# Two transformer blocks: four multiplications ahead of four additions where the branches are mixed

### Which function is being tuned?

```python
# first block
mixed = (jax.nn.sigmoid(gate_a) * (out_a @ w_branch_a[l])
         + jax.nn.sigmoid(gate_b) * (out_b @ w_branch_b[l]))
x = x + mixed @ w_out[l]
# second block
merged = gate_a * (y_a @ w_branch_a[layer]) + gate_b * (y_b @ w_branch_b[layer])
x = x + merged @ w_out[layer]
```

### What does the change do?

In each half of `branchB` and `branchF`, VectorE used to alternate: multiply bank 0, add, multiply bank 1, add, and so on. It now multiplies all four banks, and then does the four additions in a loop of their own. The operations, their operands, and the semaphores that they wait for and raise are the same.

```diff
                 elif name in ("branchB", "branchF"):
-                    first, second = ("gateA", "gateB") if name == "branchB" else ("gateH", "gateF")
+                    second = "gateB" if name == "branchB" else "gateF"
                     t = gate(second, j)
                     tile_taken(e, second, g, n)
                     e.tensor_tensor(t, ps[n][:, :], t, ALU.mult).then_inc(taken["d"], 1)
-                    e.wait_ge(taken["d"], taken_before(name, g, "d") + n + 1)
-                    e.tensor_tensor(t, t, gate(first, j), ALU.add).then_inc(mix_ready, 1)
...
             if name in ("branchB", "branchF"):
+                first, second = ("gateA", "gateB") if name == "branchB" else ("gateH", "gateF")
+                for n in range(4):
+                    t = gate(second, 4 * g + n)
+                    e.wait_ge(taken["d"], taken_before(name, g, "d") + n + 1)
+                    e.tensor_tensor(t, t, gate(first, 4 * g + n), ALU.add).then_inc(mix_ready, 1)
                 for n in range(4):
                     j = 4 * g + n
                     e.wait_ge(mixhi_ready, (DC if name == "branchF" else 0) + j + 1)
```

### Where does the old version spend its time?

One profiled execution on the slowest core, in us unless ns is written; L12 is line 12 of the kernel. 1 busy time (PEld: TensorE's weight loads), 2 busy tenths in 40 slices (PEclk: granted clock), 3 DMA queues, 4 the chain that ended last, 5 costly groups with the idle time before them and its releaser, 6 DMA issues.

```text
span 1654.5 us, 21926 instructions
## 1 busy us (share of the span) xinstructions
PE 1624.3 (98%) x7416; PEld 1282.9 (78%) x7416; DVE 560.5 (34%) x911; ACT 691.8 (42%) x1223; POOL 773.3 (47%) x605
## 2 busy tenths in 40 slices
PE   8999999999999999999999999999999999999998
PEld 6777777777888888887788777767778888888877
DVE  4134346343433333013565333551541111100044
ACT  5465454433544444223533444654343333322242
POOL 7432366543644444543765323233445444444442
PEclk9999999999999999999999999999999999999999
DMA  4522221222333333322322213221214333323212
GB/s 145 158 72 63 74 73 58 77 86 67 105 100 91 92 95 102 109 96 57 110 71 64 71 52 127 65 70 65 89 50 129 97 98 93 112 96 97 95 63 83
DMA packets 103203, 145.52 MB, mean 88 GB/s; under 512 B 11093, under 2 KB 56894, under 8 KB 102990
## 3 DMA queue, kind: packets, MB, share of 16 engines
q1 hardware_dynamic: 102958, 142.30, 28.9%
q10 hardware_dynamic: 160, 2.11, 0.4%
HBM read 142.24 MB, written 2.13 MB: 87 GB/s over the span
## 4 chain that ended last, share of the span: by engine, by line
PE 90%; DVE 4%; ACT 3%; POOL 2%; issue 1%; DMA 1%; DVEq 0%; ACTq 0%; SPq 0%
PE bank L1514 79%; PE bank L1438 2%; PE bank L1465 2%; PE bank L1453 2%; DVE work L1352 2%; PE bank L1639 2%; POOL w_lo L642 1%; PE bank L1612 1%; ACT L848 1%; POOL h_lo L491 1%; DMA w_raw<-in_w_in 1%; ACT h_hi L908 0%; DVE h_lo L491 0%; PE bank L1660 0%; PE bank L1674 0%
## 5 line engine op out<-in xcount | busy, mean ns | idle before, releaser
L642 POOL TENSOR_TENSOR w_lo<-w_raw,w_hi 128x512 fp32r<-128x512 f32 x516 | 680.7, 1328 | 733.2 <-ACT w_hi L841 732.1
L841 ACT ACTIVATE w_hi<-w_raw 128x512 fp32r<-128x512 f32 x516 | 317.6, 628 | 642.8 <-PE bank L1514 561.0
L1514 PE MATMUL bank<-h_hi,w_lo 128*128 128x512 f32 x1376 | 546.9, 397 | 11.9 <-ACT gateF L926 4.8
L1514 PE MATMUL bank<-h_hi,w_hi 128*128 128x512 f32 x1376 | 537.1, 390 | 0.0
L1514 PE MATMUL bank<-h_lo,w_hi 128*128 128x512 f32 x1376 | 536.6, 390 | 0.0
L1514 PEld LDWEIGHTS bank<-h_hi,w_lo 128*128 128x128 f32 x1376 | 258.9, 188 | 74.7 <-issue 8.8
L1514 PEld LDWEIGHTS bank<-h_hi,w_hi 128*128 128x128 f32 x1376 | 258.8, 188 | 54.8
L1514 PEld LDWEIGHTS bank<-h_lo,w_hi 128*128 128x128 f32 x1376 | 259.1, 188 | 54.0 <-issue 2.2
L1514 PE MATMUL bank<-g_hi,w_lo 128*128 128x512 f32 x352 | 137.0, 389 | 0.0
L1514 PE MATMUL bank<-g_hi,w_hi 128*128 128x512 f32 x352 | 136.9, 389 | 0.0
L1514 PE MATMUL bank<-g_lo,w_hi 128*128 128x512 f32 x352 | 136.9, 389 | 0.0
(11 more groups left out here) (262 smaller groups left out, 1619.9 us busy)
## 6 DMA issues: line engine op xcount, KB each, us to landing
w_raw<-in_w_in SPq DMA_DIRECT2D x168, 256.0 KB
w_raw<-in_w_ffn_up SPq DMA_DIRECT2D x88, 256.0 KB
w_raw<-in_w_ffn_down SPq DMA_DIRECT2D x88, 256.0 KB
w_raw<-in_w_ffn_gate SPq DMA_DIRECT2D x88, 128.0 KB
w_raw<-in_w_ffn_up SPq DMA_DIRECT2D x88, 128.0 KB
w_raw<-in_w_out SPq DMA_DIRECT2D x32, 256.0 KB
w_raw<-in_w_branch_a SPq DMA_DIRECT2D x16, 256.0 KB
w_raw<-in_w_branch_b SPq DMA_DIRECT2D x16, 256.0 KB
```

The lines of the kernel that those rows point to most:

```text
L642: e.tensor_tensor(w_lo[:, pos % SPLIT_SLOTS, :], w_raw[:, pos % RAW_SLOTS, :], w_hi[:, pos % SPLIT_SLOTS, :].bitcast(F32), ALU.subtract).t ...
L841: e.activation(w_hi[:, pos % SPLIT_SLOTS, :], w_raw[:, r, :], ACT.Copy).then_inc(hi_full, 1)
L1514: mm = e.matmul(ps[banks + n][:, :], l, r, start=k == 0 and i == 0, stop=k == p.kc - 1 and i == 2)
```

### How long did it take before?

| what | value |
| --- | --- |
| median of three runs | 1655.77 us |
| profiled execution, its own time | 1656.29 us |
| its span in the trace | 1654.5 us |
| TensorE busy (matmul) | 1624.3 us, 98% |
| VectorE busy | 560.5 us, 34% |
| ScalarE busy | 691.8 us, 42% |
| GpSimd busy | 773.3 us, 47% |
| chain that ended last | PE 90%, DVE 4%, ACT 3%, POOL 2% |

### Did it help?

About level: a run takes 0.36% less time than it did.

The kernel takes 1650.37 us after the change (median of six runs, 1648.55 to 1650.75) against 1655.87 us before: a ratio of 0.9964 with a 95% interval of 0.9954 to 0.9975, 5.5 us less. The profiled execution took 1650.52 us, its span is 1648.8 us.

What follows compares the result with a forecast made beforehand. The prediction took TensorE, busy 98% of the span, to bound the kernel. Removing four waits of 1.47 us gives 1655.8 - 5.9 = 1649.9 us, range 1649.0 to 1651.8.

Steps and rivals of the forecast that it cites:

- four halves at 1.47 us each: TensorE's matmuls into the banks VectorE reads, two halves per block: all four waits go, 4 x 1.47 = 5.9 us.
- The price: TensorE's loss per half: twelve matmuls take 4.19 us against 2.72 undisturbed, 1.47 us; listed idle is only part.
- The last bank: Fourth bank of a half: VectorE reads it at about 349.0, before an undisturbed TensorE wants it at 350.1.
- the gain lies in ScalarE's copies: Rival set up for an experiment: later, unbroken ScalarE copies give the gain without the new order, about 1650.4 us; no chance given.
- The feared way to a slower kernel: Later first sum holds ScalarE's weight rounding 1.5 us per half, weights run short: 1661.8 us; slower by over 0.2%: 0.02.
- the whole late start of the second multiplication: VectorE, each half: an addition between makes the second multiplication start 1.85 us after the first; TensorE wants banks every 0.68.

### Why the prediction came out as it did

**The main cause.** In the kernel before, TensorE stood still behind each of the four halves (two in each block) because VectorE read the PSUM banks too slowly, with an addition between any two multiplications, while the next matmuls go into the same banks. Twelve matmuls that start over 2.72 us elsewhere took 4.19 us there, and 2.72 us after the change. Measured on the starts of the same matmuls, the changed stretch of the first block gives 2.97 us and that of the second 2.93, 5.90 in all; the kernel went from 1655.87 to 1650.37 us.

**What bore out.** The forecast was 5.9 us less, from four halves at 1.47 us each (4.19 less 2.72), for 1649.9 us; 5.5 us were measured, with an interval of 4.1 to 7.6 (1655.87 times 0.0025 to 0.0046). The price was taken from the pace of the matmuls and not from the listed idle time, which shows only 1.5 us in one block and 1.4 in the other, half of it. The listed idle leaves out the slower restart: after each wait the next matmul starts 0.33 or 0.34 us later in place of 0.23, and matmuls of 0.39 us overlap, so that a gap between two records is shorter than the time lost. The last bank was estimated to be read at about 349.0 us; it was read at 349.52 in a trace that runs 0.59 us later, 348.93 on the same scale. No cost of the additions put behind shows: with the sixteen additions left out altogether the kernel took 0.9966 of the time before, with the additions put behind 0.9964.

**The rivals.** That the gain lies in ScalarE's copies, which now run in one go: with the old order of VectorE and the sums announced together, the kernel took 1.0002 of the time before, and all eight waits of TensorE for VectorE were there. The feared way to a slower kernel, weight rounding held up behind a later first sum, didn't come: ScalarE was back at its weights 5.7 us after the first multiplication of a half began (346.79 to 352.50), against 6.5 us before (346.20 to 352.68).

**The step that was incomplete.** The prediction put the whole late start of the second multiplication (1.85 us after the first) down to the addition between. But that first addition took 1.20 us in place of 0.69 because GpSimd's weight operation was running (346.29 to 347.58, the addition from 346.93 to 348.13). With that operation moved behind ScalarE's copies, and the old order, the addition took 0.69 us and the twelve matmuls 3.69 us: 0.50 of the 1.47 us were this meeting, 0.97 the order alone. This division is read from the trace; the whole kernel took 0.9992 of the time before (0.9982 to 1.0001), too near to tell it. The sum came out all the same, since the change removes both: its first addition starts at 349.44, when GpSimd is idle. The Trainium skill, page SBUF — State Buffer, section "Who interferes with whom", says that a VectorE instruction with two SBUF inputs contends with a GpSimd instruction that reads SBUF, and one with at most one SBUF input, outside the 2-port modes, doesn't. The trace agrees: the multiplication, with one input in PSUM, kept its 0.69 us beside the same GpSimd operation (346.20 and 346.29), while the addition ended 0.55 us after GpSimd did.

**What the prediction left out.** The two traces differ in more than the change: a start-up 0.59 us later, a wait for ScalarE at the beginning of block two, behind a transfer of weights, of 3.5 us in place of 2.8, and stretches at the lower clock level (1.2 GHz), worth up to 1.6 us each, that came in other places. Here they cancel to 0.2 us; they are as large as a third of the effect, and runs of one kernel spread by 3.4 us (1654.48 to 1657.89 in 22 runs of the kernel before). In these two traces the longer wait is TensorE's arrival 2.40 us earlier, against weights that landed 1.63 us earlier. Whether a gain always brings it wasn't settled: it was 2.9 us in a kernel where each addition stood one multiplication later than before, which gained as much (0.9965).

### What carries over to other kernels?

Where a matrix engine goes straight back into the banks that another engine is reading, do first what frees the banks, and the rest behind; one operation of slack was enough here: with each addition put one multiplication later, the slot took 2.80 us against 2.72. Price such a wait by the distance between starts of the same number of matmuls in a disturbed and an undisturbed slot, not by the idle time listed. And before a slow operation is put down to its place in the order, look at what GpSimd does in the same microsecond.

### What was not expected of the hardware?

An operation of VectorE that waits for the one just before it pays for that. An addition that doesn't wait for the multiplication in front of it starts 0.60 us after it (348.86 to 349.46, where each addition stood one multiplication later), although each is recorded with 0.68 us; an addition that waits for its own multiplication, in front of it, starts 0.73 us after it (346.17 to 346.90, with GpSimd's operation moved away). Four multiplications in a row without such a wait take 2.73 us, some 0.68 from start to start; with the additions left out but their waits kept, where an empty instruction also stands between, they start 0.91 us apart (346.65 to 347.56). So the order "multiply, add" costs 1.34 us for a pair and "multiply, add of the pair before" 1.20. The Trainium skill, page VectorE: DVE Perf Modes, section "The DRAIN you can't avoid", says of a chain of copies that a semaphore after each costs nothing extra. No run here has that chain; every multiplication and addition compared here raises a semaphore, and it is the wait for the one just before that cost 0.13 us.
